# A hybrid convolution and attention layer on eight cores: LayerNorm begun inside attention, K scaled before Q, and a shorter first sequence

## What was changed

- `K` is scaled (and its PSUM bank given back) before `Q`; in the first sequence too `Q` now alternates between two banks.
- Four of the 8 convolution jobs stand earlier in attention. The LayerNorm moments of 9 tiles (4 before) are taken in attention, and GpSimd computes the normalised rows of 3 tiles (`z`), which ScalarE did; three buffers `zt` instead of two. The tiles of the output stage come in the order `ORD`, those of the first attention half first, so that the first 8 don't wait for the last unit of attention. 7 buffers for `x` in the output stage instead of 5.
- The transposes of the next sequence's first tile stand in the output stage, its products are ordered V, G, U, Q, K, and the first `x` tiles, squares and scalings of the next sequence (or feed-forward block) are taken earlier; the first step of attention starts ahead of the last tile's transposes.
- Modulation chunks 6 to 11 go from the first sequence to the second, as 12 halves of 256 columns with one buffer. The cast of `w_gate` goes from the second sequence's projection stage to the first sequence's attention.
- The band matrices came from memory as 128 x 24576 f32. Now 128 x 3072 are loaded and VectorE expands them in 16 operations during the first projection stage.
- The first two tiles of `x` are loaded at the very start.

```diff
-GROUPS = (0, 1, 4, 8, 12, 16)
+GROUPS = (0, 3, 6, 10, 16)
+
+ORD = [r for h in range(2) for r in range(NT) if SLOT[r] // 8 == h]
...
-CONV_AT = (9, 13, 23, 33, 43, 53, 63, 73)
+CONV_AT = (9, 13, 23, 29, 43, 49, 59, 63)
+
+MOMENTS_AT = (64, 66, 68, 70, 70, 73, 74, 74, 77)
+
+X2AHEAD = 7
...
+EXPANDS = ((0,), (1,), (2, 3), (4,), (5, 6), (7,), (8, 9), (10,), (11, 12), (13,), (14,), (15,))
...
-    taps = din("taps", [128, 24576])
+    taps = din("taps", [128, 3072])
...
-        xt2 = [at(f"xt2{i}", (V0, V0 + 4096, U0 + 4096, U0 + 8192, U0 + 12288)[i], [128, D], F32) for i in range(5)]
-        zt = [at(f"zt{i}", V0 + 8192 + 2048 * i, [128, 512], F32) for i in range(2)]
+        xt2 = [at(f"xt2{i}", o, [128, D], F32) for i, o in
+               enumerate((U0 + 4096, U0 + 8192, U0 + 12288, V0 + 4096, V0 + 16640 + 49152 + 24576, V0 + 16640 + 49152 + 28672, V0))]
+        zt = [at(f"zt{i}", o, [128, 512], F32) for i, o in enumerate((V0 + 14336, V0 + 8192, V0 + 10240))]
...
-                for n, (col, bank, free) in enumerate(((1024, qb, T.v_q), (1536, 7, T.v_k), (2048, 0, T.a_v),
-                                                       (512, 1, T.a_sg), (0, 2, T.v_u))):
+                qb = 3 if g % 2 else 6
+                cols = {"Q": (1024, qb, T.v_q, g - 1), "K": (1536, 7, T.v_k, g), "V": (2048, 0, T.a_v, g),
...
+                first = g >= NT and g % NT == 0
+                for name in "VGUQK" if first else "QKVGU":
+                    col, bank, free, n = cols[name]
...
                     if col != 1024:
                         q.wait_ge(T.d_wre[col // 512], 16 * (g // NT))
-                    q.wait_ge(free, g - 1 if n == 0 and g > NT else g)
+                    q.wait_ge(free, n)
...
                     for kk in range(8):
                         i = mm(pp[:, bank, :], hT[:, kk, :], w_in_sb[col // 512][:, kk, :], kk == 0, kk == 7)
                     i.then_inc(T.p_in, 1)
+                    if name == "K" and NT + 2 <= g < NT + 14:
+                        ada_half(g - NT - 2)
...
-                        mm(pp[:, PO[i % 3] + n, :], QKTs[:, m, SLOT[i], :], w_out_sb[:, m, n * 512:(n + 1) * 512],
+                        mm(pp[:, PO[i % 3] + n, :], QKTs[:, m, SLOT[ORD[i]], :], w_out_sb[:, m, n * 512:(n + 1) * 512],
...
-                if b == 0:
-                    q.wait_ge(T.v_ada, 4)
-                else:
-                    q.wait_ge(T.a_yT, b * NT)
-                for it in range(NT + 3):
-                    if it == 2 and b > 0:
-                        q.wait_ge(T.v_res, 2 * b * NT)
-                    if 0 <= it - 1 < NT:
+                n = (b + 1) * NT
+                for it in range(NT + 2):
+                    if (1 if b == 0 else 2) <= it < NT + 1:
                         s2(b * NT + it - 1)
                     if 0 <= it - 2 < NT:
                         s3(b * NT + it - 2)
-                    if 0 <= it - 3 < NT:
+                    if b == 0 and it in (4, 5):
+                        ada(it)
+                    if 0 <= it - 3 < NT - 1:
                         s4(b * NT + it - 3)
-                    if b == 0 and 5 <= it < 13:
-                        ada(it - 1)
+                q.wait_ge(T.a_hT, n)
+                q.wait_ge(T.v_qkT, n - 2)
+                qk(b, 0, 0, 0)
+                q.wait_ge(T.v_k, n)
+                q.wait_ge(T.v_q, n)
+                qk(b, 0, 0, 1)
+                s4(n - 1)
                 a1_over(q, b)
-                q.wait_ge(T.v_ada, 12)
                 units = [(hp, hf, t) for hp in range(4) for hf in range(2) for t in range(10)]
                 for S, kind, m in SLOTS:
+                    if S < 2:
+                        continue
                     if kind == "step":
                         qk(b, *units[m])
                     else:
                 q.wait_ge(T.v_ev, 32 * (b + 1))
                 q.wait_ge(T.a_nrm, 40 * (b + 1) - 1)
                 project_att(b, 1)
-                a2_over(q, b)
+                project_att(b, 2)
                 q.wait_ge(T.d_woB, 32 * (b + 1))
-                project_att(b, 2)
                 yT(b, 0)
                 for i in range(NT):
                     if i + 1 < NT:
                         yT(b, i + 1)
                     project_conv(b, i)
                     if 3 <= i + 2 < NT:
+                        if i + 2 == 8:
+                            a2_over(q, b)
                         project_att(b, i + 2)
+                    if i == NT - 2 and b + 1 < NB:
+                        s2(n)
...
                 e.activation(out=small[:, 160:161], in_=warm[:, 0:1], func=AF.Silu).then_inc(T.a_pre, 1)
-                a2_over(q, b)
-                z(b, 0)
-                z(b, 1)
+                silu(b, 0)
                 for i in range(NT):
-                    silu(b, i)
-                    if i + 2 < NT:
-                        z(b, i + 2)
+                    if i + 1 < NT:
+                        silu(b, i + 1)
+                    if i == 0:
+                        a2_over(q, b)
                     yT(b, i)
-                    if i in (10, 11) and b + 1 < NB:
-
-                        q.wait_ge(T.a_z, b * NT + 12)
-                        s1((b + 1) * NT + i - 10)
-                    if b + 1 == NB and i in (6, 7):
-                        q.wait_ge(T.a_z, b * NT + 5)
-                        square(0, i - 6)
-                    if b + 1 == NB and i == 8:
+                    if i + 3 < NT:
+                        z(b, i + 3)
+                    if i in (8, 10) and b + 1 < NB:
+                        s1((b + 1) * NT + i // 2 - 4)
+                    if b + 1 == NB and i in (1, 2):
+                        square(0, i - 1)
+                    if b + 1 == NB and i == 3:
...
+            def expand(n):
...
+                e.tensor_tensor(out=toep[:, 4 * n:4 * n + 4].rearrange("p k m (r c) -> p (k m r) c", c=8),
+                                in0=tapc[:, 4 * n:4 * n + 4].rearrange("p k m r -> p (k m r)").unsqueeze(2)
+                                .broadcast_to([128, 192, 8]),
+                                in1=small[:, 224:232].unsqueeze(1).broadcast_to([128, 192, 8]),
+                                op=ALU.mult).then_inc(T.v_tp, 1)
...
+                for it in range(NT + 2):
                     if (0 if b == 0 else 1) < it < NT:
                         s1(b * NT + it)
                     if 0 <= it - 2 < NT:
                         s3(b * NT + it - 2)
+                        scale_k(b * NT + it - 2)
+                    if b == 0 and it in (4, 5):
+                        ada(it)
+                    if b == 1 and 4 <= it < 16:
+                        ada_half(it - 4)
                     if 0 <= it - 3 < NT:
                         s4(b * NT + it - 3)
                     if 0 <= it - 2 < NT:
-                        s3b(b * NT + it - 2)
+                        scale_q(b * NT + it - 2)
                         s3c(b * NT + it - 2)
-                    if b == 0 and 5 <= it < 13:
-                        ada(it - 1)
+                    if b == 0 and it >= 6:
+                        for m in EXPANDS[it - 6]:
+                            expand(m)
+                q.wait_ge(T.v_qkT, n - 1)
+                fill4(b, 0, (0, 1))
+                s4(n - 1)
                 a1_over(q, b)
-                q.wait_ge(T.a_sq, (b + 1) * NT)
-                fill4(b, 0)
+                q.wait_ge(T.a_sq, n)
+                fill4(b, 0, (2, 3))
                 fill1(b, 0)
                 for n in range(80):
...
-                        moments(b, 2 * n - 148)
-                        moments(b, 2 * n - 147)
                     if t > 5:
                         mask(un, t)
-                    if n == 8:
...
+                    for i, at_n in enumerate(MOMENTS_AT):
+                        if at_n == n:
+                            moments(b, i)
                 evacuate(b * 8 + 7)
-                for i in range(4, 8):
-                    moments(b, i)
+                done = len(MOMENTS_AT)
+                moments(b, done)
                 attended(b * 8 + 7)
-                for i in range(8, NT):
+                for i in range(done + 1, NT):
                     moments(b, i)
                 for i in range(NT):
                     residual(b, i)
-                    if b + 1 < NB and i == 11:
-                        s1((b + 1) * NT)
-                    if b + 1 < NB and i == 14:
-                        s1((b + 1) * NT + 1)
-                    if b + 1 == NB and i in (9, 13):
-                        prologue(0, (i - 9) // 4)
+                    if b + 1 < NB and i in (9, 12):
+                        s1((b + 1) * NT + (i - 9) // 3)
+                    if b + 1 == NB and i in (3, 5):
+                        prologue(0, (i - 3) // 2)
...
+            def load_ada_half(h):
+                q.wait_ge(T.p_adh, h)
+                if h == 0:
+                    q.wait_ge(T.a_yc, NT)
+                c0 = 3 * D + 256 * h
```

(122 more changed lines are left out.)

286 lines of the change are left out of this document (150 added, 136 removed).

## What the kernel has to compute

```python
for l in range(DEPTH):                      # DEPTH = 1
    mod = silu(c) @ w_ada[l] + b_ada[l]     # six rows of 1024 for each sequence
    shift_m, scale_m, gate_m, shift_f, scale_f, gate_f = split(mod, 6)
    h = rms_norm(x, g_mix[l]) * (1 + scale_m) + shift_m
    a, g, q, k, v = split(h @ w_in[l], ...) # w_in: 1024 x 2560
    # convolution part: GLU, depthwise conv of width 31, LayerNorm over channels, silu
    y_conv = silu(layer_norm(dwconv31(a * sigmoid(g)) + b_dw, g_conv_ln, b_conv_ln))
    # attention part: 8 heads of 64, q and k normed, three dilated bands (128,1) (512,4) (2048,16)
    y_att = dilated_attention(rms_norm(q, g_q) / 8, rms_norm(k, g_k), v)
    x = x + gate_m * (concat(y_conv, y_att) @ w_out[l])
    h = rms_norm(x, g_ffn[l]) * (1 + scale_f) + shift_f
    x = x + gate_f * ((silu(h @ w_gate[l]) * (h @ w_up[l])) @ w_down[l])   # w_gate: 1024 x 2816
```

## The kernel as it stood

| what | value |
|---|---|
| median of 3 runs | 3579.49 us (3578.72 to 3587.42) |
| the profiled execution | 3570.72 us |
| its span on the slowest core | 3569.7 us (cores 3549.6 to 3569.7) |
| busy PE, VectorE, ScalarE, GpSimd | 90%, 35%, 36%, 31% |
| PE on the chain that ended last | 67% |
| DMA on that chain | 12% |
| bytes moved by the DMA queues | 365.19 MB |
| granted TensorE clock, mean of each core | 0.964 to 0.966 |

### Profiler output for the unedited kernel

One profiled execution on the slowest core, in us unless ns is written; L12 is line 12 of the kernel. 1 busy time (PEld: TensorE's weight loads), 2 busy tenths in 40 slices (PEclk: granted clock), 3 DMA queues, 4 the chain that ended last, 5 costly groups with the idle time before them and its releaser, 6 DMA issues.

```text
span 3569.7 us, 67754 instructions; the slowest of 8 cores (3549.6 to 3569.7 us)
## 1 busy us (share of the span) xinstructions
PE 3205.8 (90%) x25568; PEld 2116.3 (59%) x25568; DVE 1261.4 (35%) x2159; ACT 1291.2 (36%) x2203; POOL 1103.8 (31%) x860
## 2 busy tenths in 40 slices
PE   2887878887898789887899999999999999999998
PEld 1333634464345534463677777777777777777776
DVE  1333664456544654466222222222222222222221
ACT  1333844376346744484122222222222222222221
POOL 2552057604572167405022121212122221212121
PEclk7998999999999999998999999999999999999999
DMA  9679475565656475558511112111121211211110
GB/s 175 129 148 160 112 252 124 115 133 161 195 120 128 101 259 122 124 117 274 163 55 41 54 52 56 54 37 54 36 72 42 54 49 42 72 36 54 36 54 30
DMA packets 307758, 365.19 MB, mean 102 GB/s; under 512 B 202240, under 2 KB 250880, under 8 KB 303472
## 3 DMA queue, kind: packets, MB, share of 16 engines
q1 hardware_dynamic: 286816, 317.35, 32.0%
q0 software_dynamic: 20624, 43.52, 8.2%
HBM read 281.56 MB, written 117.01 MB: 112 GB/s over the span
## 4 chain that ended last, share of the span: by engine, by line
PE 67%; DMA 12%; DVE 7%; issue 4%; POOL 4%; ACT 3%; SPq 3%; DVEq 0%; ACTq 0%; POOLq 0%
PE pp L303 66%; DMA s_xt<-x 6%; DMA x1s<-s_xt 2%; POOL s_small L1051 2%; DMA vscr<-s_v_sb 2%; SPq L1313 1%; DVE s_o_sb L864 1%; DVE s_cv L879 1%; DMA s_wa<-w_ada 1%; DVE s_o_sb L863 1%; ACT s_sqq L596 1%; ACT s_PT L624 1%; SPq L1221 1%; DVE s_small L787 1%; DVE pp L901 1%
## 5 line engine op out<-in xcount | busy, mean ns | idle before, releaser
L994 DVE TENSOR_TENSOR s_actT<-pp,s_sgB 128x256 bf16<-128x256 f32 x704 | 295.9, 424 | 1266.5 <-ACT s_sgB L731 1219.6
L303 PE MATMUL pp<-s_h2T,s_wg 128*128 128x256 bf16 x5632 | 731.3, 273 | 10.6 <-DMA s_h2T<-s_hbB 10.6
L731 ACT ACTIVATE s_sgB<-pp 128x256 f32<-128x256 f32 x704 | 270.6, 385 | 1278.7 <-PE pp L303 1193.5
L303 PE MATMUL pp<-s_h2T,s_wu 128*128 128x256 bf16 x5632 | 731.6, 273 | 0.0
L303 PE MATMUL pp<-s_wd,s_actT 128*128 128x512 bf16 x2816 | 722.7, 379 | 3.7 <-DVE s_actT L994 3.7
L303 PEld LDWEIGHTS pp<-s_h2T,s_wg 128*128 128x128 bf16 x5632 | 551.6, 98 | 224.8 <-issue 11.1
L303 PE MATMUL pp<-s_w_in_sb,s_hT 128*128 128x512 bf16 x2560 | 592.7, 389 | 76.4 <-DVE s_qkb L813 39.2
L303 PEld LDWEIGHTS pp<-s_h2T,s_wu 128*128 128x128 bf16 x5632 | 551.9, 98 | 64.6
L303 PEld LDWEIGHTS pp<-s_w_in_sb,s_hT 128*128 128x128 bf16 x2560 | 250.0, 100 | 392.5 <-issue 129.1
L303 PEld LDWEIGHTS pp<-s_wd,s_actT 128*128 128x128 bf16 x2816 | 275.5, 98 | 187.4 <-issue 5.0
L1108 POOL TENSOR_TENSOR s_hbB<-s_t1B,s_modm 128x1024 bf16<-128x1024 f32 x64 | 150.4, 2350 | 726.5 <-DVE s_t1B L916 726.5
(11 more groups left out here) (106 smaller groups left out, 3025.0 us busy)
## 6 DMA issues: line engine op xcount, KB each, us to landing
s_xt<-x SPq DMA_DIRECT2D x128, 512.0 KB, 6.6
x1s<-s_xt SPq DMA_DIRECT2D x64, 512.0 KB, 7.3
s_x1b<-x1s SPq DMA_DIRECT2D x32, 1024.0 KB, 6.1
out<-s_ot SPq DMA_DIRECT2D x64, 512.0 KB, 2.9
vscr<-s_v_sb SPq DMA_DIRECT2D x128, 192.0 KB
s_V<-vscr SPq DMA_DIRECT2D x32, 768.0 KB, 8.0
s_wa<-w_ada POOLq DMA_DIRECT2D x12, 1024.0 KB, 35.8
s_w_in_sb<-wib SPq DMA_DIRECT2D x12, 1024.0 KB, 9.5
```

The lines of the kernel that those rows point to most:

```text
L303: return e.matmul(o, lhsT=l, rhs=r, start=st, stop=sp, skip_group_check=True)
L731: e.activation(out=sgB[J % 2][:], in_=pp[:, 4 + J % 4, 0:256], func=AF.Silu).then_inc(T.a_gu, 1)
L994: e.tensor_tensor(out=actT[J % 5][:], in0=pp[:, 4 + J % 4, 256:512], in1=sgB[J % 2][:], op=ALU.mult).then_inc(T.v_act, 1)
```

## Expected

Before the feed-forward part, PE was taken to set the pace only mid-projection and wait at seams. Terms 55 + 20 - 10 + 25 + 44 + 24 + 8 - 20 = 146 us off 3579.5 gave 3433 us, range 3385 to 3500.

## Measured

Run time stayed within half a per cent, up by 0.49%.

The change made the kernel slower: 3602.19 us in the median of 9 runs, against 3582.36 us for the kernel before, also of 9, measured beside it. The ratio is 1.0049, with a 95% interval of 1.0028 to 1.0069. The forecast was 3433 us.

The account below looks back on a forecast made before the run.

Parts of the forecast that it names:

- Second sequence, "will stall now and then; I charge 20 in all": Second sequence: 12 half chunks bring 11 us of PE work, and the single buffer sometimes stalls; 20 us charged in all.
- a way to the other side: Half chunks each land a tile late, costing 13 us, and DMA contention eats the seams: about 3595 us; slower, chance 0.03.
- Steady stages, "K first comes 0.7 us earlier: minus 25": Steady projection stages: PE waited 39.2 us for scaled K; scaling K first delivers it 0.7 us earlier, saving 25 us.
- First sequence, 55 and 20 us less, 10 more for the cast of `w_gate`: First sequence: less load traffic saves 55 us, double-banked Q 20; the cast inside the first attention costs 10.
- Attention to output stage, 11 us in each of four sequences: Seam from attention to output stage: three tiles normalised ahead return 11 of about 19 us per sequence, 44 in all.
- Output stage to next projection, 8 us each: Seam from output stage to next projection: last-residual wait of 7 us, three times, plus restart chain; 8 us each, 24 saved.
- Feed-forward start, 8 us: Start of the feed-forward part: PE waited 10.6 us for the first block; 8 us saved.
- The chance of 0.95 for "faster": Whole kernel: probability 0.95 that the change makes it faster by over 0.3%.

## Looking back

### Why the prediction failed

**Main cause.** The change gained some 3% and lost more than that in the projection stages, by two things the forecast had as a small cost and as a gain. The single buffer for the half chunks of modulation weights, refilled by a load that stands behind the gain product in GpSimd's program, closed a loop of 19.2 us a tile (mean) in 12 tiles of the second sequence: with the load alone moved ahead of the roots the ratio to the kernel before fell from 1.0049 to 0.9863, some 66 us of 3570. And K's scaling, put ahead of the copy of the transposes on VectorE, held that engine and lengthened the steady tiles: with both scalings behind the copy, Q first, the kernel took 3469.68 us instead of 3522.08, 52 us less on the same chip. The rest of the change is worth what is then left, 0.9714 (0.9697 to 0.9731), about 102 us.

**Second sequence, "will stall now and then; I charge 20 in all": this step failed, and it alone turns the sign.** Its projection stage took 272.2 us instead of 169.2, 103 more, and the waits for half chunks were 78.6 us of them; some 2 us more in each of the 12 turns, an estimate, are the lower clock that followed the waits (0.86 in this stage, 0.95 with the load moved). The forecast took the refill for something that goes on beside the tile and meets it late now and then; it did not trace where the load is issued. It was begun behind the gain product, which waited for VectorE's Q scaling, which waited for the copy of transposes that PE computes after the product with the previous half chunk. With PE's product moved behind U, and the load left alone, the kernel took 3524.55 us: the same cure at another link. With the load moved and Q scaled first, this stage was 16.7 us longer than the third sequence's (177.6 against 160.9): what the forecast charged is near what the halves cost without the loop.

The forecast named a way to the other side: each half chunk a tile late, 13 us each, and the seams eaten by DMA contention, about 3595 us, with a chance of 0.03 for slower. That its time is near the measured one is in part luck. The half chunks cost 8.6 us each and not 13, the seams came out as forecast, and what stands in for them in the sum is the scaling of K.

**Steady stages, "K first comes 0.7 us earlier: minus 25": failed, with the wrong sign.** PE's wait for K was real (39.2 us before), and it stayed (41.2 us), since the wait's length was set not by the 0.7 us on VectorE but by a loop through both engines. By putting K's scaling first in VectorE's order the change let it wait, 4.97 us in each steady tile, in front of a copy whose input was ready for the last 2.2 of them. The third sequence's projection stage was 171.3 us before, 170.8 after and 160.9 with Q first: the other parts of the change had made about 10 us there that the place and order of the scalings took back. The likely part is x loaded further ahead: in that stage ScalarE had waited 51.9 us for x, in 14 times, and now waited 7.0. No run moved those loads back, so this is argued. With K first but behind the copy the kernel took 3484.63 us, so the place of K's scaling is about two thirds of the 52 us and the order the rest.

**First sequence, 55 and 20 us less, 10 more for the cast of `w_gate`: mis-sized.** Projection stage, the pause behind it and attention together fell by 21 us (366.4 to 345.0), where 65 were forecast; the period's other 13 belong to the seam and the pause behind the output stage, which the forecast counts apart. The step that failed is the reading of the chain: the 50 us of V's stores were taken for time that PE would get back. These are the pieces, from the chain of the kernel before (start, duration, what), and PE's whole wait for V there:

```profile
271.28 29.69 DMA vscr<-s_v_sb
302.46 20.20 DMA vscr<-s_v_sb
```

```profile
PE pp L303 <- DMA s_V<-vscr: 12.9, 1, 12.9
```

They lie at the end of the stage, which ended at 299.3 us and not at about 340: PE had products of the last tiles until then and those of attention from 312.5, so that only 12.9 us of them were PE's. All waits of PE from 60 to 345 us were 87 us before and 55 after. And the stage did not inherit a free path: its products still took 203.3 us (220.1 before) where a steady stage took 171. The forecast had no term at all for the 16 expansions, 2.57 us each on VectorE in front of the scaling of x; with each cut to a memset of 1.34 us the kernel was 8.9 us faster. Place and order of the K scaling took another 12 us of this stage (198.6 to 186.2), and a lower clock on the profiled core's die 5 to 9 in this one profile. What the cast cost is not shown: the first attention took 132 us with it and 133 without it.

**Attention to output stage, 11 us in each of four sequences: the mechanism was right, the gain was in part spent.** The seam in the third sequence, from the last attention product to the first product on the convolution half, fell from 19.0 to 8.4 us, as counted. But attention there grew from 116.4 to 124.9 us and the output stage from 62.5 to 67.0, where the forecast had no term for either. Taking the moments of five tiles back out of attention brought only 2 us of it back. In the output stage ScalarE shows a wait of up to 6.7 us for the next sequence's x, behind which the next silu stands in its program; that this is the 4.5 us was argued from the trace and not tried.

**Output stage to next projection, 8 us each: right in size.** The pause between the last output product and the next sequence's first projection product went from 7.9 to 9.1 us to about 0.7.

**Feed-forward start, 8 us: gained, and given back later.** The 10.6 us wait in front of the first feed-forward product is gone. But from the first to the last of these products it now took 18 us longer, where the forecast had no term; in the later runs they took 1845 to 1855 us, 4 to 14 more than before. In their first 120 us PE waited 13.9 us instead of 3.7, 4.8 of them for the fourth sequence's last residual, and the granted clock of the first 100 us was 0.91 instead of 0.97. The load of the second block of x stands behind the issues of weight loads (L1473) in SyncE's program. In the kernel after:

```profile
1751.73 4.56 SPq L1473
1756.33 2.03 SPq L1473
1758.40 3.99 SPq L1473
1762.44 4.77 SPq L1473
1767.25 7.45 DMA s_x1b<-x1s
```

ScalarE waited 13.7 us for that block with the silu of the running block behind; before the change it had waited 9.1. The weight loads begin in the fourth sequence, which is now 30 us shorter and leaves them less time. No run moved that load, so this is read from the trace only.

**The chance of 0.95 for "faster"** rested on adding gains that were each read from the trace before. None of the costs could be: the half chunks' loop, K's place and the expansions all exist only in the new order of the programs.

### What to carry to other kernels

When a transfer is put into a software pipeline with one buffer, write down the whole turn, from the landing through the consumer and everything that stands before the next issue in the issuing engine's program; its sum, not the transfer's length, is the new tile time if it exceeds the old. Here 7 to 8 us of transfer made a turn of 19.2. An instruction moved earlier in an in-order engine is only early if its input is ready there: if it has to wait, all behind it wait too, and one with its input ready should stand first. A wait of the bounding engine is not worth what its last link gives back when a loop through other engines sets it. And a transfer's share of the chain is not what the engine gets back: look at how long the engine itself stood still for it.

### What the runs showed of the hardware

- VectorE's scaling of x, with both inputs in SBUF, took 1.27 us at best, 1.45 where GpSimd's gain product ran over its first 0.37 us and 2.04 where it ran over its first 0.96 us; the same operation, shape and data type. The Trainium skill, page "SBUF — State Buffer", section "Who interferes with whom", states that a VectorE instruction with two SBUF inputs contends with a GpSimd instruction that reads SBUF. The traces agree: the added time is 0.18 and 0.77 us.
- The cost of K's scaling in front of the copy is that of an in-order queue: VectorE was idle 4.97 us a tile, the last 2.2 of them with the copy's input ready, and took up the copy only behind K's scaling. The Trainium skill, page "TensorE: Matmul & The Clock Gate", section "Architectural detail: the array is 16× 32×32, not 1× 128×128", says of ScalarE and VectorE that their queues are strict first in, first out; the trace agrees.
- A memset of 128 x 1536 bf16 took 1.34 us on VectorE and the product whose place it took 1.74 to 2.58 us.
- In the profiled execution after the change, the mean granted clock of TensorE was 0.82 to 0.83 on cores 4 to 7 from 120 to 280 us and 0.95 to 0.98 on cores 0 to 3, with the same work; 0.82 lies between its two levels of 1.2 and 2.4 GHz, and the median product of 512 columns took 437 ns there instead of 379. The first projection stage was 203.3 us on core 5 and 194.7 to 198.4 on cores 0 to 3. On the cores read in the other runs that median was 379 ns, so 5 to 9 us of this profile's first sequence are not the change's.
- Where PE waited 6.5 us for each half chunk, the mean granted clock was 0.86 (497 to 770 us), and its products with 256 columns took 417 ns in the median. With the load moved and one such wait left they took 272 ns, at 0.95 (494 to 698 us).
